# Up projections with activations held still: 512 weight columns moving, results turned by VectorE blocks and transfers

**Profile.** One profiled execution on the slowest core, in us unless ns is written; L12 is line 12 of the kernel. 1 busy time (PEld: TensorE's weight loads), 2 busy tenths in 40 slices (PEclk: granted clock), 3 DMA queues, 4 the chain that ended last, 5 costly groups with the idle time before them and its releaser, 6 DMA issues.

```text
span 2328.4 us, 36329 instructions
## 1 busy us (share of the span) xinstructions
PE 2315.0 (99%) x12646; PEld 2016.8 (87%) x12646; DVE 1695.7 (73%) x2132; ACT 1053.8 (45%) x1157; POOL 2.8 (0%) x9
## 2 busy tenths in 40 slices
PE   9999999999999999999999999999999999999998
PEld 7888888888888888888888888888888888888887
DVE  7979889868788788765555666666788788786544
ACT  6444444554444444434445444444444444444443
POOL 0000000000000000000000000000000000000000
PEclk9999999999999999999999999999999999999999
DMA  7555555565656656566665656565656656667765
GB/s 230 173 176 161 174 167 166 172 199 181 194 180 194 189 181 198 182 198 192 191 192 184 192 189 189 183 192 178 200 183 193 192 180 197 190 199 213 216 189 158
DMA packets 385416, 436.96 MB, mean 188 GB/s; under 512 B 14384, under 2 KB 330160, under 8 KB 385200
## 3 DMA queue, kind: packets, MB, share of 16 engines
q1 hardware_dynamic: 384320, 433.36, 59.9%
q10 hardware_dynamic: 1008, 2.43, 0.3%
HBM read 431.54 MB, written 2.10 MB: 186 GB/s over the span
## 4 chain that ended last, share of the span: by engine, by line
PE 98%; DVE 1%; DMA 0%; ACT 0%; issue 0%; SPq 0%; DVEq 0%; ACTq 0%
PE acc L1247 47%; PE acc L1257 25%; PE acc L1314 7%; PE acc L1313 7%; PE acc L1315 7%; PE acc L1270 3%; PE acc L1278 1%; PE side L1440 1%; PE side L1417 0%; DMA raw<-in_hgrn_w_in 0%; DVE w_parts L672 0%; PE side L1434 0%; PE side L1223 0%; DVE xn L728 0%; DVE sq_acc L1013 0%
## 5 line engine op out<-in xcount | busy, mean ns | idle before, releaser
L672 DVE TENSOR_TENSOR w_parts<-raw,w_parts 128x1024 fp32r<-128x1024 f32 x816 | 983.8, 1223 | 561.8 <-PE acc L1257 298.1
L402 ACT ACTIVATE w_parts<-raw 128x1024 fp32r<-128x1024 f32 x815 | 856.4, 1058 | 941.4 <-PE acc L1247 611.1
L1247 PE MATMUL acc<-xn,w_parts 128*128 128x512 f32 x4352 | 1041.9, 391 | 4.4 <-DVE ta L699 3.5
L1247 PEld LDWEIGHTS acc<-xn,w_parts 128*128 128x128 f32 x4352 | 800.8, 189 | 160.8 <-DVE ta L699 3.7
L1257 PEld LDWEIGHTS acc<-xn,w_parts 128*128 128x128 f32 x4352 | 557.4, 191 | 20.7 <-DVE w_parts L672 0.4
L1257 PE MATMUL acc<-xn,w_parts 128*128 128x256 f32 x4352 | 567.0, 283 | 0.0
L1313 PE MATMUL acc<-w_parts,act 128*128 128x512 f32 x704 | 274.1, 389 | 0.0
L1314 PE MATMUL acc<-w_parts,act 128*128 128x512 f32 x704 | 273.9, 389 | 0.0
L1315 PE MATMUL acc<-w_parts,act 128*128 128x512 f32 x704 | 273.9, 389 | 0.0
L1313 PEld LDWEIGHTS acc<-w_parts,act 128*128 128x128 f32 x704 | 132.2, 188 | 27.5
L1315 PEld LDWEIGHTS acc<-w_parts,act 128*128 128x128 f32 x704 | 132.2, 188 | 27.4
(11 more groups left out here) (138 smaller groups left out, 892.3 us busy)
## 6 DMA issues: line engine op xcount, KB each, us to landing
raw<-in_ffn_w_up SPq DMA_DIRECT2D x352, 512.0 KB, 3.6
raw<-in_ffn_w_down SPq DMA_DIRECT2D x176, 512.0 KB, 4.7
raw<-in_hgrn_w_in SPq DMA_DIRECT2D x127, 512.0 KB, 3.7
raw<-in_sc_w_in SPq DMA_DIRECT2D x96, 512.0 KB, 4.6
raw<-in_hgrn_w_out SPq DMA_DIRECT2D x32, 512.0 KB, 3.9
raw<-in_sc_w_out SPq DMA_DIRECT2D x32, 512.0 KB, 4.4
h<-in_x SPq DMA_DIRECT2D x3, 512.0 KB, 6.9
final_w<-in_final_norm ACTq DMA_DIRECT2D x1, 1024.0 KB, 6.9
```

Source lines behind the costliest of these rows:

```text
L402: nc.scalar.activation(w_parts[:, c % RING, :, 0, :], raw[:, c % RING], ACT.Copy).then_inc(hi_ready, 1)
L672: v.tensor_tensor(w_parts[:, c % RING, :, 1, :], raw[:, c % RING], w_parts[:, c % RING, :, 0, :].bitcast(F32), ALU.subtract).then_inc(lo_r ...
L1247: o = mm(to[:, j, :], w[:, q, 0, j * P:(j + 1) * P], src[:, k * KW + q, :, :].rearrange("p n t -> p (n t)"), start=begin and q == 0, stop= ...
```

**Timings so far.**

| what | value |
|---|---|
| time, median of 3 runs (lowest to highest) | 2330.92 us (2330.58 to 2331.58) |
| profiled execution, its span | 2330.18 us, 2328.4 us |
| busy TensorE, VectorE, ScalarE | 99%, 73%, 45% |
| DMA engines' share, 700 to 900 us (up) and 2150 to 2250 us (down) | 0.61 and 0.67 |
| landing of a down weight load after its issue, median | 4.7 us |
| ScalarE's issues: x and parameters at the start, final norm | 0.44, 0.41 and 0.34 us |
| first tap of a convolution, 128x256 on VectorE | 0.35 us |
| 32x32 block transpose of 128x1024 on VectorE | 1.24 us |
| addition of a correction, 128x512 on VectorE | 0.68 us |

**Reference program.**

```python
def causal_dwconv(u, w):                     # y_t = sum_k w[k] * u_{t-K+1+k}, K = 3
    ...
def conv_glu_ffn(xn, w_up, conv_w, w_down):
    u = causal_dwconv(xn @ w_up, conv_w)
    gate, val = jnp.split(u, 2, axis=-1)
    return (jax.nn.silu(gate) * val) @ w_down

for i in range(DEPTH):                       # DEPTH = 2
    mix = hgrn2_mixer(...) if i % 2 == 0 else short_conv_mixer(...)
    h = h + mix
    h = h + conv_glu_ffn(rms_norm(h, norm_ffn[i]), ffn_w_up[i], ffn_conv[i], ffn_w_down[i])
return rms_norm(h, final_norm)
```

**Modification.** Both up phases take the down phases' form: no correction half, one accumulator a group, and tokens on partitions in the result. After the last chunk of a group VectorE transposes the two 128x512 results by 32x32 blocks into `turned`; SyncE and ScalarE issue eight transfers each that bring the blocks to the right partitions in `moved`; VectorE scales from there by the norm, at step 3 of the next group, and convolves at steps 4 and 5. A few steps of the first group of the program, and the final turn's places, are moved.

```diff
-UP0 = Phase(HGRN_OUT, 11, 2, DT, scales=2)
+UP0 = Phase(HGRN_OUT, 11, 2, DT, scales=2, corrects=False, parts=1)
...
-UP1 = Phase(SC_OUT, 11, 2, DT, scales=2)
+UP1 = Phase(SC_OUT, 11, 2, DT, scales=2, corrects=False, parts=1)
...
-X_LOADED_BEFORE = {2: 1, 4: 2, 6: 3}
+X_LOADED_BEFORE = {2: 1, 4: 2, 5: 3}
...
-FOLD_OUT_AT = 5
+FOLD_OUT_AT = 4
...
-TURN_H_AT = [3, 6, 17, 24]
-MOVE_H_AT = [12, 20, 28, 36]
+TURN_H_AT = [7, 11, 19, 26]
+MOVE_H_AT = [16, 22, 28, 36]
+MOVES = 16
+SCALED_AT, CONV_AT, SILU_AT, PRODUCT_AT, SPLIT_HIGH_AT, SPLIT_LOW_AT = 3, (4, 5), 6, 6, 8, 9
...
+        def move(e, a, q):
+
+            e.dma_start(moved[q * QUARTER:(q + 1) * QUARTER, :, a, :], turned[a * QUARTER:(a + 1) * QUARTER, :, q, :]) \
+                .then_inc(moved_in, 16)
...
+            def move_half(i, phase, g):
+
+                sp.wait_ge(turned_ready, at(i, phase.groups, moved_groups[phase] + g + 1))
+                for a in (2, 3):
+                    for q in range(4):
+                        move(sp, a, q)
...
+                            if up is phase and kk == phase.cpg - 1 and (g or not first):
+                                move_half(i if g else i - 1, phase, 1 - g)
...
+                    if kk == phase.cpg - 1:
+                        act_e.wait_ge(turned_ready, at(i, phase.groups, moved_groups[phase] + g + 1))
+                        for a in (0, 1):
+                            for q in range(4):
+                                move(act_e, a, q)
...
+            def turn_group(i, phase, g):
+
+                a = phase.a0 + g
+                dve.wait_ge(hi_used, at(i, phase.cpi, phase.c0 + (g + 1) * phase.cpg + RING))
+                dve.wait_ge(lo_used, at(i, phase.cpi, phase.c0 + (g + 1) * phase.cpg + RING))
+                for b in range(T // P):
+                    o = v.transpose(turned[:, b], acc[:, a % SETS, b, :].rearrange("p (j q f) -> p q j f", q=4, f=QUARTER))
+                o.then_inc(turned_ready, 1)
...
+            def scaled_moved(i, phase, g, dst):
+
+                group = moved_groups[phase] + g + 1
+                dve.wait_ge(moved_in, at(i, phase.groups * MOVES * 16, group * MOVES * 16))
...
-                    if kk == 0:
+                    if step == SCALED_AT:
                         late[1] = 0
+                        scaled_moved(i, phase, 1, u)
+                    elif step == CONV_AT[0]:
                         await_scaled(i, phase, 1)
                         convolve(late_link, tb, conv + FT + i * TG, 2 * FT, (0, 1))
-                    elif kk == 1:
+                    elif step == CONV_AT[1]:
...
-                    if kk == phase.cpg - 1:
-                        scaled(i, phase, g, g, pad[:, :, TAPS - 1:])
-                    if (g, kk) == (1, 0):
+                    if (g, kk) == (1, SCALED_AT):
+                        scaled_moved(i, phase, 0, u)
+                    if (g, kk) == (1, CONV_AT[0]):
                         await_scaled(i, phase, 0)
                         convolve(lambda ins: link(ins, i), ta, conv + i * TG, 2 * FT, (0, 1))
```

More of the change, by code:

```diff
@@ L83, in steps @@
         elif first and g == 0 and self is HGRN_IN:
-            order = [(part, k) for k in range(self.cpg // 2) for part in range(2)]
+            order = [(0, 0), (1, 0), (0, 1), (1, 1), (0, 2), (0, 3), (1, 2), (1, 3)]
         elif first and g == 0 and self.cpg == 8:
@@ L106 @@
 SC_OUT = Phase(SC_IN, 2, 2, DT, corrects=False)
-UP1 = Phase(SC_OUT, 11, 2, DT, scales=2)
+UP1 = Phase(SC_OUT, 11, 2, DT, scales=2, corrects=False, parts=1)
 DOWN1 = Phase(UP1, 2, 2, FT, corrects=False, parts=1)
 CHUNKS = DOWN1.c0 + DOWN1.n * DOWN1.cpi
-X_LOADED_BEFORE = {2: 1, 4: 2, 6: 3}
+X_LOADED_BEFORE = {2: 1, 4: 2, 5: 3}
 LATE_PARAMETERS_BEFORE = 7
 X_BEFORE_SPLIT = {0: 0, 2: 1}
-X_LATE = {0: 2, 2: 3}
+X_LATE = {0: 2, 1: 3}
 BOUND_AT = 1
@@ L188, in trunk @@
         pair_parts = scratch("pair_parts", [P, 2, TG * P], F32R)
+        scratch_at.close()
+        scratch("under_turned", [P, (FT - DT - TG) * 2 * T])
+        turned = scratch("turned", [P, T // P, 4, P])
+        moved = scratch("moved", [P, T // P, 4, P])
         scratch_at.close()
@@ L269, in trunk @@
         final_w_loaded = sem("final_w_loaded")
+        turned_ready = sem("turned_ready")
+        moved_in = sem("moved_in")
         h_turned = sem("h_turned")
@@ L294, in trunk @@
         y_tok = h[:].rearrange("p j t -> p (j t)").rearrange("p (b n) -> p b n", b=T // P)
+        moved_groups = {UP0: 0, UP1: UP0.n * UP0.groups}
         block = ctx.enter_context(nc.Block())
@@ L325, in move_h, with stream @@
                     .then_inc(h_moved[m % 2], 16)
-            def stream(phase, w, column):
+            def move_half(i, phase, g):
[3 more added lines that the diff above has]
+                        move(sp, a, q)
+            def stream(phase, w, column, up=None):
                 def body(i, first):
@@ L332, in body @@
                             c = phase.c0 + g * phase.cpg + kk
+                            if up is phase and kk == phase.cpg - 1 and (g or not first):
+                                move_half(i if g else i - 1, phase, 1 - g)
+                            if up and up is not phase and first and (g, kk) == (0, up.cpg - 1):
+                                move_half(up.n - 1, up, up.groups - 1)
                             if first and phase is HGRN_IN and g == 0 and kk in X_LOADED_BEFORE:
@@ L370, in _ @@
             stream(HGRN_OUT, hgrn_w_out[0], lambda i, g: i * (2 * GC) + g * GC)
-            stream(UP0, ffn_w_up[0], lambda i, g: i * GC + g * FF)
-            stream(DOWN0, ffn_w_down[0], lambda i, g: i * (2 * GC) + g * GC)
+            stream(UP0, ffn_w_up[0], lambda i, g: i * GC + g * FF, UP0)
+            stream(DOWN0, ffn_w_down[0], lambda i, g: i * (2 * GC) + g * GC, UP0)
             stream(SC_IN, sc_w_in[0], lambda i, g: i * (2 * GC) + (g // 3) * GC + [D, 2 * D, 0][g % 3])
             stream(SC_OUT, sc_w_out[0], lambda i, g: i * (2 * GC) + g * GC)
-            stream(UP1, ffn_w_up[1], lambda i, g: i * GC + g * FF)
-            stream(DOWN1, ffn_w_down[1], lambda i, g: i * (2 * GC) + g * GC)
+            stream(UP1, ffn_w_up[1], lambda i, g: i * GC + g * FF, UP1)
+            stream(DOWN1, ffn_w_down[1], lambda i, g: i * (2 * GC) + g * GC, UP1)
             y = out[0].rearrange("(b p) n -> p b n", p=P)
@@ L482, in pieces @@
                         root(rs_n)
-                    if (g, kk) == (1, 2):
+                    if (g, kk) == (1, SILU_AT):
                         act_e.wait_ge(conv_ready, at(i, 1, n + 1))
                         nc.scalar.activation(ta[:], ta[:], ACT.Silu).then_inc(silu_ready, 1)
+                    if kk == phase.cpg - 1:
[3 more added lines that the diff above has]
+                                move(act_e, a, q)
                 phase_of(phase, pieces)
@@ L796, in residual_phase @@
                 phase_of(phase, pieces, ahead=ahead, into=lambda g: tb)
+            def turn_group(i, phase, g):
[5 more added lines that the diff above has]
+                o.then_inc(turned_ready, 1)
+                dve.wait_ge(turned_ready, at(i, phase.groups, moved_groups[phase] + g + 1))
+                v.sem_inc(acc_free, 1)
+            def scaled_moved(i, phase, g, dst):
+                group = moved_groups[phase] + g + 1
+                dve.wait_ge(moved_in, at(i, phase.groups * MOVES * 16, group * MOVES * 16))
+                by_block = [P, T // QUARTER, TG, QUARTER]
+                v.tensor_tensor(dst.rearrange("p j (s t) -> p s j t", t=QUARTER),
+                                moved[:].rearrange("p b a (j t) -> p (b a) j t", j=TG),
+                                rs[:, 0:T].rearrange("p (s t) -> p s t", t=QUARTER)[:, :, None, :].to_broadcast(by_block),
+                                ALU.mult).then_inc(scaled_ready, 1)
             def up_phase(phase, n, rs_n, rs_stage, conv):
@@ L801, in up_phase, with late_steps @@
                 late_base = late[0]
-                def late_steps(i, g, kk):
+                u = pad[:, :, TAPS - 1:]
+                def late_steps(i, step):
                     def late_link(ins):
@@ L808, in late_link @@
                         dve.wait_ge(late_chain, at(i, late_links, late_base + late[1]))
-                    if g or kk > 4:
-                        return
-                    if kk == 0:
+                    dst = act[:, bass.ds(i * TG, TG), :, :]
+                    if step == SCALED_AT:
                         late[1] = 0
+                        scaled_moved(i, phase, 1, u)
+                    elif step == CONV_AT[0]:
                         await_scaled(i, phase, 1)
                         convolve(late_link, tb, conv + FT + i * TG, 2 * FT, (0, 1))
-                    elif kk == 1:
+                    elif step == CONV_AT[1]:
                         late_link(convolve(late_link, tb, conv + FT + i * TG, 2 * FT, (2, 3)))
-                    elif kk == 2:
+                    elif step == PRODUCT_AT:
```

(20 more changed lines are left out.)

**Effect.** New time over old: 1.0402, so slower.

The changed kernel takes 2424.97 us (median of four runs, 2419.52 to 2427.60); the kernel before took 2330.75 us beside it. The ratio is 1.0402, 95% interval 1.0390 to 1.0415: 94 us slower.

What follows compares the result with a forecast made beforehand. A once-a-group chain of 22.9 us, against 22.2 before, was to bound the up projections: 0.7 us over 44 groups, some 30 us more. The prediction took 40 us, giving 2371 us, range 2306 to 2420.

Steps and rivals of the forecast that it cites:

- TensorE gains 24 us from the new form: Up projections: 12 matmuls of 512 columns a chunk, 2.709 us instead of 2.778, gain 24 us over 352 chunks.
- VectorE's work stays the same: Four correction additions an iteration go and four transposes of about their length come, so VectorE's work is unchanged.
- A chain from turn to turn, slower than TensorE, sets the pace: New once-a-group chain in the up projections: about 22.9 us a group, against 21.7 TensorE needs now and 22.2 before.
- VectorE's three chunks of lead: VectorE's lead in the up projections was to hide the chain once, not every group.
- The chain's length, 22.9 us a group and 40 us over the kernel before: Turn, issues, landing, splits, scaling, convolution: 22.9 us a group, some 30 us more over 44 groups; 40 us taken.
- SyncE's block of issues and the load behind it: Eight transfers at 0.61 us, 4.9 us together, before SyncE's next weight load, which lands after 3.6 us.
- ScalarE's block: Eight transfers that ScalarE issues once a group before its next split; no separate total given.
- Faster if an issue costs under 0.4 us: Issues under 0.4 us, or sooner load landing, fit the chain under TensorE: 2307 us; faster was given chance 0.28.
- A landing of 4.7 us for the up loads would make it 79 us: Up loads landing after 4.7 us, as the down projections' 2 KB rows do, instead of 3.6: 79 us more.

**Why the prediction was right in its direction and wrong in its size.**

**Main cause.** The up projections went from 22.2 to 24.6 us a group because each group's turn is followed by eight transfer issues on ScalarE, some 0.65 us from one to the next, ahead of the next weight split, and VectorE, which needs that split, waits 5.3 us for it every group. With all transfers left out the kernel took 2304.44 us; with ScalarE's eight alone kept, 2414.00; with SyncE's alone, 2375.04; with both, 2424.97. Their bytes do not matter: at an eighth of them it took 2422.31. Their place does: with all of them made, but issued one load (SyncE) and one split (ScalarE) later, it took 2375.62.

**TensorE gains 24 us from the new form, with the activations held still: right, though the changed kernel does not show it.** Without the transfers the kernel is 26 us faster than before, TensorE is never idle between 700 and 900 us, and a chunk takes 2.715 us where 2.709 was forecast. Some of the 26 us lie ahead of the up projections: in the changed kernel the first up load goes out 4 us earlier.

**VectorE's work stays the same: right.** It is busy for 1694.6 us, 1695.7 before; a 128x512 transpose out of PSUM takes 0.69 us, the addition it replaces took 0.68.

**A chain from turn to turn, slower than TensorE, sets the pace: right.** VectorE's three chunks of lead do not hide it: VectorE idles 5.30 us for ScalarE's split in one traced group and 5.23 us in the next, so the delay comes again before the lead is won back.

**The chain's length, 22.9 us a group and 40 us over the kernel before: this is the step that failed.** The sum followed SyncE's block of issues and the load behind it. ScalarE's block was named but never summed, and its branch is the longer: turn 1.3, block 5.6, split 1.06, then 16.3 us of VectorE's steps (four splits with the last parts of the product between them, the scaling, two convolution steps, one more split) are 24.3 us in the group from 767.3 to 791.6 us. With ScalarE's transfers alone the kernel took 83 us more than before, with SyncE's beside them 94. With SyncE's alone it took 2375.04 us, 44 more, where the prediction said 2371. That this is so close is partly luck: two groups took 47.1 us in that trace, 23.55 a group and not 22.9, which over 44 groups would be 59 us more than the 22.2 of before.

**Faster if an issue costs under 0.4 us: the condition did not hold.** ScalarE's issues of these transfers have a median of 0.618 us and SyncE's 0.612, close to the 0.59 us of the final turn of the kernel before. ScalarE's own few, of other shapes, were no guide, and the prediction misread them: at the start they took 0.41 and 0.44 us, and only the one of the final norm, much later, took under 0.4 (0.34). With the chain out of the way 2307 us was forecast; 2304.44 was measured without the transfers.

**A landing of 4.7 us for the up loads would make it 79 us: half right.** They land later than before, after 4.1 us (3.6 before), but not after 4.7. It is not the transfers that delay them, as they land after 4.0 us with all transfers left out. The later landing lengthens SyncE's branch, which is not the longer one.

The Trainium skill, in "Perfetto Trace Analysis", section "DMA Instruction — HWDGE (DVE, Sync)", says that the sequencer is free for its next instruction only at the end of the issue's reported time. The trace agrees: issues stand in a row with 0.03 us between them, and ScalarE's split starts 0.19 us after the last.

**What to carry to other kernels.**

Price an issued transfer as time of the engine that issues it, and ask what stands behind it in that engine's order: eight issues of 0.62 us a group, ahead of a weight split, cost this kernel nothing in busy time and 110 us in its end. Sum every branch of a chain that comes back once a group, not only the first one found, and compare the longest with the pace of the bound engine; VectorE's lead of three chunks did not hide a delay that came every group. In a trace, look at the engine's queue too before believing the releaser named for an idle stretch.

**What was not expected of the hardware.**

A 32 KB transfer between partitions takes longer to issue (median 0.612 us on SyncE, 0.618 on ScalarE) than a 512 KB up weight load (0.373 us on SyncE), and with an eighth of its bytes about as long (0.606 and 0.618 us). The Trainium skill, in "SBUF — State Buffer", section "The DMA setup-cost knee", says that a transfer's fixed cost, setup included, does not scale with bytes; these runs agree, for the issue.

Soon after an idle stretch of 2.8 us TensorE fell to half speed. The changed kernel, TensorE alone: the matmul that ends the idle stretch, then three stretches (window, length, busy time and number of matmuls, granted clock, DMA share, GB/s):

```profile
776.65 0.50 PE L1373 MATMUL acc<-w_parts,xn 128*128 128x512 f32 x1 [2.82 <-DVE w_parts L706]
```

```profile
766.00:773.60 7.60, 7.60 (x35) 1.00 0.45 120
777.40:780.50 3.10, 3.10 (x8) 0.50 0.73 183
781.00:792.00 11.00, 11.00 (x51) 1.00 0.71 227
```

At 0.50 (1.2 GHz) eight matmuls stand 0.43 us apart in place of 0.23. That is not the main cause of the slower kernel: VectorE's turn did not wait for TensorE between 700 and 900 us, and the kernel with SyncE's eight alone, whose TensorE never idled over 1.1 us in that stretch and kept a granted clock of 1.00, is 44 us slower than the kernel before too. Whether the half speed adds a few us to the changed kernel, no run shows.
